# First mixer of a diffusion step: two convolution columns on GpSimd, smaller fill pieces and a later half of the recurrence

**Profiler page.** One profiled execution on the slowest core, in us unless ns is written; L12 is line 12 of the kernel. 1 busy time (PEld: TensorE's weight loads), 2 busy tenths in 40 slices (PEclk: granted clock), 3 DMA queues, 4 the chain that ended last, 5 costly groups with the idle time before them and its releaser, 6 DMA issues.

```text
span 1371.8 us, 17819 instructions; the slowest of 8 cores (1363.8 to 1371.8 us)
## 1 busy us (share of the span) xinstructions
PE 1227.7 (89%) x6753; PEld 576.7 (42%) x6870; DVE 434.9 (32%) x653; ACT 421.6 (31%) x601; POOL 105.9 (8%) x162
## 2 busy tenths in 40 slices
PE   0697999998678678998899999999998999999999
PEld 0243444444233234443444444444444544444444
DVE  0231212247773573521112343211234244211111
ACT  2441111137565864611111233111134245111100
POOL 1200000012201010011000000100000000100000
PEclk9898999999898689999999999999998899999999
DMA  9899745415232456379984305997613504995011
GB/s 180 177 167 171 116 86 92 93 13 115 62 66 53 79 94 123 62 122 171 171 153 78 59 1 86 168 174 142 121 32 123 93 4 72 166 169 97 8 59 57
DMA packets 27939, 139.79 MB, mean 102 GB/s; under 512 B 5072, under 2 KB 5328, under 8 KB 15952
## 3 DMA queue, kind: packets, MB, share of 16 engines
q0 software_dynamic: 22096, 121.12, 51.9%
q1 hardware_dynamic: 5760, 17.52, 3.7%
HBM read 251.33 MB, written 8.40 MB: 189 GB/s over the span
## 4 chain that ended last, share of the span: by engine, by line
PE 78%; DMA 8%; DVE 5%; ACT 5%; issue 4%; POOL 1%; DVEq 0%; ACTq 0%; POOLq 0%; SPq 0%
PE pp L355 42%; PE pp L421 22%; DMA RING<-wada 7%; PE pp L443 4%; PE pp L686 2%; PE pp L365 2%; ACT SCR L748 2%; PE pp L504 1%; PE pp L579 1%; ACT H L748 1%; PE pp L564 1%; DVE WD L979 1%; PE pp L567 1%; ACT WD L748 1%; PE pp L376 1%
## 5 line engine op out<-in xcount | busy, mean ns | idle before, releaser
L355 PE MATMUL pp<-H,RING 128*128 128x512 bf16 x2879 | 645.4, 383 | 20.5 <-ACT H L748 15.5
L355 PEld LDWEIGHTS pp<-H,RING 128*128 128x128 bf16 x2944 | 288.7, 99 | 368.9 <-issue 32.9
L748 ACT ACTIVATE SCR<-pp 128x512 f32<-128x512 f32 (+2 forms) x230 | 154.3, 673 | 557.2 <-PE pp L355 495.4
L421 PE MATMUL pp<-HID,WD 128*128 128x512 bf16 x1377 | 303.9, 379 | 1.8
L979 DVE TENSOR_TENSOR HID<-SCR,pp 128x512 bf16<-128x512 f32 x176 | 121.0, 687 | 474.0 <-PE pp L355 466.2
L421 PEld LDWEIGHTS pp<-HID,WD 128*128 128x128 bf16 x1408 | 137.1, 98 | 164.3
L982 DVE SCALAR_TENSOR_TENSOR X<-pp,COEF,X 128x512 f32<-128x512 f32 x96 | 72.1, 751 | 252.1 <-PE pp L421 221.0
L748 ACT ACTIVATE SCR<-X 128x512 bf16<-128x512 f32 (+1 forms) x96 | 58.8, 626 | 223.4 <-DVE X L982 194.4
L365 PE MATMUL pp<-SC,RING 128*128 128x1 bf16 x1152 | 34.6, 164 | 65.4 <-DMA RING<-wada 53.4
L748 ACT ACTIVATE H<-SCR,MOD,COEF 128x512 bf16<-128x512 f32 x96 | 71.7, 804 | 7.3 <-DVE SCR L979 7.2
L979 DVE TENSOR_TENSOR SCR<-X,SCR 128x512 f32<-128x512 f32 x96 | 62.3, 686 | 29.8 <-ACT SCR L748 29.7
(11 more groups left out here) (87 smaller groups left out, 561.5 us busy)
## 6 DMA issues: line engine op xcount, KB each, us to landing
RING<-wgu POOLq DMA_DIRECT2D x44, 1024.0 KB, 16.6
RING<-wada POOLq DMA_DIRECT2D x36, 1024.0 KB, 12.2
WD<-wdn POOLq DMA_DIRECT2D x44, 512.0 KB, 24.2
RING<-win POOLq DMA_DIRECT2D x5, 1024.0 KB, 8.9
X<-xin SPq DMA_DIRECT2D x2, 2048.0 KB, 12.8
RING<-wout POOLq DMA_DIRECT2D x4, 1024.0 KB, 9.1
yout<-X SPq DMA_DIRECT2D x16, 256.0 KB, 2.0
RING<-btab POOLq DMA_DIRECT2D x4, 896.0 KB, 8.2
```

The source lines that it names most:

```text
L355: ins = e.matmul(out, wv[:, k, cols], H[:, k, tk(t)], start=k == 0, stop=k == 7)
L421: ins = e.matmul(PS[4 + g % 2], WD[:, f, d * 128:(d + 1) * 128], HID[:, f, tk(t)], start=f == 0, stop=f == NF - 1)
L748: return e.activation(out=out, in_=in_, func=func, **kw)
```

**Old kernel.**

- time, median of 3: 1377.87 us (1376.58 to 1380.94)
- profiled execution: time, span of the slowest core: 1373.46 us, 1371.8 us
- busy in the span: TensorE, VectorE, ScalarE, GpSimd: 89%, 32%, 31%, 8%
- chain of waits: TensorE, DMA, VectorE, ScalarE: 78%, 8%, 5%, 5%
- mixer of the first layer, on the slowest core: from about 302 us to about 566 us; out_proj begins at 530 us

**Reference program.**

```python
def mix_ab(h, ...):
    q, k, v, xb, gb = jnp.split(h @ w_in, [...], axis=-1)      # each 512 wide
    q = rms_norm(q, q_g) * HEAD_DIM ** -0.5; k = rms_norm(k, k_g)   # per head of 64
    o = neighbourhood_attention(q, k, v, k_ctx, v_ctx, rpb)    # or context_attention
    xc = depthwise_conv_centred(xb, conv_w, conv_b)            # 4 taps along the positions
    r = sigmoid(block_diag(xc, w_r)); i = sigmoid(block_diag(xc, w_i))   # forward and backward
    a = exp(8 * r * log_sigmoid(lam)); u = sqrt(1 - a * a) * (i * xc)
    h_f = scan(h = a_f * h + u_f); h_b = the same, reversed
    y_b = (h_f + h_b) * gelu(gb)
    return concatenate([o, y_b]) @ w_out
```

**Modification.**

- The convolution of columns 2 and 3 leaves VectorE. VectorE only copies the projection out of PSUM (`xb_f32`), and GpSimd does the taps with products in a scratch tile and additions (`conv` in its program).
- The projection of column 2 of xb (`xb(2, ...)`) moves from ahead of the first attention items into the fill; all fill matmuls come in pieces of four.
- VectorE multiplies gates by the convolved input (`i_xc(0)` to `i_xc(3)`) behind the first q and k casts instead of ahead of them.
- q and k of units 5 and 6 are projected between the two halves of the attention, among the gate matmuls; unit 4 is normalised right after the first half.
- The results of two modulation slabs use other PSUM banks, and some waits follow the new order.

```diff
--- before.py
+++ after.py
@@ -82,19 +82,20 @@
 
-CONV0, CONV1 = (0, 7, 14, 22), (7, 14, 22, 30)
+CONV0, CONV1 = (0, 7, 14, 25), (7, 14, 25, 36)
 
 QK_PP = (3, 0, 3, 3, 3, 3, 3, 3)
 
-FILL = {1: [("ss", 2)], 3: [("q", 3, 0, 6)], 4: [("q", 3, 6, 8), ("k", 3, 0, 4)], 5: [("k", 3, 4, 8)], 8: [("ss", 3)],
-        10: [("xb", 0)], 11: [("xb", 1)],
-        18: [("q", 4, 0, 6)], 19: [("q", 4, 6, 8), ("k", 4, 0, 4)], 20: [("k", 4, 4, 8)], 23: [("ss", 4)],
-        25: [("q", 5, 0, 6)], 26: [("q", 5, 6, 8), ("k", 5, 0, 4)], 27: [("k", 5, 4, 8)],
-        28: [("q", 6, 0, 6)], 29: [("q", 6, 6, 8), ("k", 6, 0, 4)], 30: [("k", 6, 4, 8)], 33: [("ss", 6)],
-        34: [("q", 7, 0, 6)], 35: [("q", 7, 6, 8), ("k", 7, 0, 4)], 36: [("k", 7, 4, 8)], 39: [("ss", 7)],
-        43: [("ada", 3)], 47: [("ada", 4)], 51: [("ada", 5)]}
-
-NORMS_AT = {2: 2, 9: 3, 24: 4, 34: 6, 40: 7}
+FILL = {0: [("ss", 2)], 2: [("q", 3, 0, 4)], 3: [("q", 3, 4, 8)], 4: [("k", 3, 0, 4)], 5: [("k", 3, 4, 8)], 8: [("ss", 3)],
+        10: [("xb", 2, 0, 0, 4)], 11: [("xb", 2, 0, 4, 8)], 12: [("xb", 2, 1, 0, 4)], 13: [("xb", 2, 1, 4, 8)],
+        16: [("xb", 3, 0, 0, 4)], 17: [("xb", 3, 0, 4, 8)], 18: [("xb", 3, 1, 0, 4)], 19: [("xb", 3, 1, 4, 8)],
+        21: [("q", 4, 0, 4)], 22: [("q", 4, 4, 8)], 23: [("k", 4, 0, 4)], 24: [("k", 4, 4, 8)], 27: [("ss", 4)],
+        29: [("ss", 6)], 31: [("q", 7, 0, 4)], 32: [("q", 7, 4, 8)], 33: [("k", 7, 0, 4)], 34: [("k", 7, 4, 8)],
+        37: [("ss", 7)], 43: [("ada", 3)], 46: [("ada", 4)], 49: [("ada", 5)]}
+
+ADA_PS = {(0, 11): 4, (0, 14): 5}
+
+NORMS_AT = {1: 2, 9: 3, 30: 6, 38: 7}
 
...
@@ -362,7 +363,7 @@
                 for k in range(8):
-                    ins = e.matmul(PS[7][:, cc:cc + 1], w[:, k, cc * 128:(cc + 1) * 128], SC[:, k:k + 1],
+                    ins = e.matmul(PS[ADA_PS.get((l, s), 7)][:, cc:cc + 1], w[:, k, cc * 128:(cc + 1) * 128], SC[:, k:k + 1],
                                    start=k == 0, stop=k == 7)
@@ -448,14 +449,18 @@
 
-        def xb(j, t):
+        def xb(j, t, k0=0, k1=8):
             use = ("in", "S0" if j < 2 else "S1")
             filled(use)
             if j == 2:
-                q.wait_ge(s_sig, 8)
+                q.wait_ge(s_qrs, 7)
             if j == 3:
-                q.wait_ge(s_qrs, 7)
-            mm8(PS[(0, 2, 2, 6)[j] + t], slab(use), slice((j % 2) * 128, (j % 2) * 128 + 128), t, s_xbm)
+                q.wait_ge(s_xf, 1)
+            w, c0 = slab(use), (j % 2) * 128
+            for k in range(k0, k1):
+                ins = e.matmul(PS[(0, 2, 6, 6)[j] + t], w[:, k, c0:c0 + 128], H[:, k, tk(t)], start=k == 0, stop=k == 7)
+            if k1 == 8:
+                ins.then_inc(s_xbm, 1)
 
@@ -493,11 +498,9 @@
                 elif u == 4:
-                    q.wait_ge(s_cv, CONV1[3])
-                elif u in (3, 5, 7):
+                    q.wait_ge(s_xf, 2)
+                elif u in (3, 5, 6, 7):
                     q.wait_ge(s_qrs, 2 * (u - 1) + 1)
-                elif u == 6:
-                    q.wait_ge(s_adad, ADA_N[ADA_MIX[2]] + 1)
             c0 = half * 256 + (j % 2) * 128
@@ -547,7 +550,6 @@
                 q.wait_ge(s_qrs, 3)
-                q.wait_ge(s_cv, CONV1[2])
             if n in (J_END[1], J_END[1] + 1):
@@ -573,6 +575,8 @@
                 q.wait_ge(s_aob, ci - 1)
+            if n == J_END[1]:
+                q.wait_ge(s_adad, ADA_N[ADA_MIX[2]] + 1)
             q.wait_ge(s_ae, n + 1)
@@ -597,7 +601,7 @@
                     elif what[0] == "xb":
-                        xb(3, what[1])
+                        xb(*what[1:])
                     else:
@@ -638,8 +642,6 @@
             values(7)
-            xb(2, 0)
-            xb(2, 1)
             qk(1, 0)
@@ -655,12 +657,21 @@
             gates(9)
+            gates(10)
+            qk(5, 0, 0, 4)
+            gates(11)
+            qk(5, 0, 4, 8)
+            gates(12)
+            qk(5, 1, 0, 4)
+            gates(13)
+            qk(5, 1, 4, 8)
+            gates(14)
+            ada(*ADA_MIX[1])
+            gates(15)
+            ada(*ADA_MIX[2])
             qk_ss(5)
-            for m in range(10, 16):
-                gates(m)
-            q.wait_ge(s_qrs, 11)
-            ada(*ADA_MIX[1])
-            ada(*ADA_MIX[2])
+            qk(6, 0)
+            qk(6, 1)
             attention(J_END[1], J_END[3])
@@ -912,6 +923,7 @@
             attention(0, J_END[1])
+            qk_rs(4)
             for j in (2, 3):
@@ -1013,7 +1025,7 @@
             q.wait_ge(s_adam, n + 1)
-            tt_(MOD[:, l, j, c0:c0 + 4], PS[7][:, 0:4], par("b_ada", l * 72 + j * 8 + c0, 4), ALU.add).then_inc(s_adad, 1)
+            tt_(MOD[:, l, j, c0:c0 + 4], PS[ADA_PS.get((l, s), 7)][:, 0:4], par("b_ada", l * 72 + j * 8 + c0, 4), ALU.add).then_inc(s_adad, 1)
             if s % 6 == 3:
@@ -1102,18 +1114,12 @@
 
-            xp, xc = PP[(0, 1, 1, 3)[j]][:], XC[j % 2]
+
+            xp, xc = PP[j][:], XC[j]
             xs, cs = xp.rearrange("p (s t) -> p s t", s=4), xc.rearrange("p (s t) -> p s t", s=4)
             n = CONV1[j] - 8
-            if step == 0:
-                q.wait_ge(s_xbm, (3, 4, 6, 8)[j])
-                q.wait_ge(s_ui, 2 * (j - 1))
-                ts(xc, xp, par("conv_w", 4 + j), par("conv_b", j), ALU.mult, ALU.add).then_inc(s_cv, 1)
             if step == 1:
-                if j < 2:
-                    q.wait_ge(s_c0, j + 1)
-                else:
-                    q.wait_ge(s_cv, n + 1)
+                q.wait_ge(s_c0, j + 1)
                 w = par("conv_w", j)
@@ -1128,8 +1134,12 @@
                 q.wait_ge(s_cv, n + 7)
-                q.wait_ge(s_bdm, 4 * (j - 1))
-                e.tensor_copy(out=XCB[j % 2], in_=xc).then_inc(s_cv, 1)
+                e.tensor_copy(out=XCB[j], in_=xc).then_inc(s_cv, 1)
+
+        def xb_f32(j):
+            q.wait_ge(s_xbm, 2 * j + 2)
+            q.wait_ge(s_us, j - 1)
+            e.tensor_copy(out=T2[j - 2], in_=PP[3][:]).then_inc(s_xf, 1)
 
@@ -1147,6 +1157,7 @@
                 q.wait_ge(s_us, jd - 3)
+                q.wait_ge(s_cv, CONV1[jd - 2])
             if jd in (6, 7):
@@ -1223,86 +1234,80 @@
             qk_f32(0)
-            i_xc(0)
-            vout(4)
-            i_xc(1)
-            vout(5)
-            i_xc(2)
-            vout(6)
-            i_xc(3)
-            vout(7)
+            for tt in range(4, 8):
+                vout(tt)
             a_a(0)
             a_a(1)
+            qk_f32(1)
             a_a(2)
+            a_a(3)
             qk(0)
-            qk_f32(1)
-            a_a(3)
             qk_f32(2)
-            for step in range(4):
-                conv(2, step)
             qk(1)
 
+            i_xc(0)
+            i_xc(1)
             u_s(0)
+            qk(2)
             u_s(1)
-            qk(2)
             scan(0)
             divided(0)
+            qk_f32(3)
+            scan(1)
+            i_xc(2)
+            divided(1)
+            i_xc(3)
             u_s(2)
-            scan(1)
-            qk_f32(3)
-            divided(1)
             mixed(0)
+            qk(3)
             u_s(3)
             divided(2)
-            qk(3)
+            xb_f32(2)
             scan(2)
             divided(3)
-
-            for step in range(4):
-                conv(3, step)
+            scan(3)
             divided(4)
-            scan(3)
-            qk_f32(4)
+            xb_f32(3)
             mixed(1)
             divided(5)
+            qk_f32(4)
+            divided(6)
+            divided(7)
+
             qk(4)
-            divided(6)
-            qk_f32(5)
-            divided(7)
-
             i_xc(4)
             i_xc(5)
+            qk_f32(5)
             i_xc(6)
+            ada(*ADA_MIX[1])
             i_xc(7)
+            ada(*ADA_MIX[2])
             for jd in range(4, 8):
                 a_a(jd)
             qk(5)
-            ada(*ADA_MIX[1])
-            ada(*ADA_MIX[2])
+            qk_f32(6)
 
             u_s(4)
             u_s(5)
-            qk_f32(6)
             scan(4)
+            qk(6)
             divided(8)
-            qk(6)
+            scan(5)
             u_s(6)
-            scan(5)
             qk_f32(7)
             divided(9)
             mixed(2)
+            u_s(7)
+            qk(7)
             divided(10)
-            qk(7)
-            u_s(7)
             scan(6)
             divided(11)
-
             ada(*ADA_MIX[3])
             scan(7)
             divided(12)
             ada(*ADA_MIX[4])
+            mixed(3)
             divided(13)
-            mixed(3)
             ada(*ADA_MIX[5])
@@ -1399,6 +1404,32 @@
 
+        def conv(j):
+
+            xf, xc = T2[j - 2], XC[j % 2]
+            prod = T2[3]
+            xs, ps = xf.rearrange("p (s t) -> p s t", s=4), prod.rearrange("p (s t) -> p s t", s=4)
+            n = CONV0[j]
+            q.wait_ge(s_xf, j - 1)
+            q.wait_ge(s_ui, 2 * (j - 1))
+            q.wait_ge(s_us, 4)
```

(28 more changed lines are left out.)

**Outcome.** New time over old: 1.0028, so close to no change.

The changed kernel took 1382.75 us (median of 17 runs) against 1378.68 us before in the same comparison: ratio 1.0028, interval 1.0018 to 1.0037. It is slower by about 4 us. The prediction was 1363 us, range 1352 to 1378. All medians here are over every execution, while ratios and intervals leave out those in which the cores of a die showed a lower granted clock and a longer time.

The account below looks back on a forecast made before the run. The prediction held that in the first mixer TensorE is not the limit but waits for short chains over VectorE and ScalarE. Terms 6 - 2 + 10 gave 14 us gained, some perhaps lost to later weight loads: 1363 us, range 1352 to 1378.

Parts of the forecast that it names:

- of the 11 us about 6 survive in the first half: First half of attention: convolutions on GpSimd from about 385 us, unit 4 ready about 428, keeping about 6 of 11 us.
- The first items start 11 us earlier: Before the first attention item: column 2's convolution block (6.6 us) and four gate products (5.5 us) leave the path, about 11 us.
- Between the halves 2 us more: Between the attention halves: one more pair of ScalarE operations for unit 4 costs 2 us; the 32 moved matmuls are free.
- The second half 10 us less: Second half of attention: 54 us instead of 64, without the moved matmuls (about 7 us) and unit 6's late chain.
- The strongest way to slower: GpSimd's operations take twice as long, unit 4 comes 40 us later, time about 1400 us; slower overall was given 0.12.

**Why the prediction was wrong.**

**The main cause.** The two convolutions take GpSimd 41 us (43.8 us from their start at 403.4 us to the end of the squares behind them), and TensorE's sum for attention unit 4, which every later stage follows, waits 22.2 us for the squares:

```profile
424.51 0.60 PE L583 MATMUL pp<-SCR,HID 128*128 128x256 bf16 x4 [0.92 <-ACT SCR L759]
447.33 1.01 PE L514 MATMUL pp<-HID,BLK 128*128 128x512 bf16 x2 [22.22 <-POOL HID L1405]
```

With the convolutions back on VectorE and all the rest of the change kept, the kernel took 1372.4 us (ratio to the kernel before 0.9949, against 1.0028 for the full change): the move to GpSimd costs some 11 us, and the other parts together gain 7. The step of the prediction that failed is "of the 11 us about 6 survive in the first half": it put the start of GpSimd's chain 16 us too early. With the chain on GpSimd shortened by 7.5 us (a faster form of its products) and nothing reordered, the stage behind the wait came 7.6 us earlier. With the squares moved between the convolutions the stage came 19 us earlier, and the kernel went from a ratio of 1.0028 to 0.998.

**"The first items start 11 us earlier": they started 2.9 us earlier.** Two things went wrong in this term.

- The convolution of column 2 was taken at its full 6.6 us. But the normalisation behind it had a second operand: ScalarE's factor for unit 1. The timeline of ScalarE before shows it:

```profile
355.60 1.11 ACT L748 ACTIVATE SCR<-pp,SM 128x1024 f32<-128x1024 f32 x1
356.80 1.06 ACT L748 ACTIVATE SCR<-SCR 128x1024 f32<-128x1024 f32 x1
```

  It was ready at 357.86 us, and VectorE reached the normalisation at 361.15. Only 3.3 us could be gained unless the factor came earlier too. It came 1.3 us earlier after the change (54.97 us from the mixer's first projection, 56.27 before), so the normalisation started 4.5 us earlier; but it then ran beside GpSimd's squares and took 2.37 us instead of 0.75, which leaves the 2.9.
- The four products of gate and convolved input, 5.5 us, were counted as serial work. They lay for the most part in gaps: VectorE was copying values as TensorE produced them, every 1.7 to 2.2 us. Without the products the gaps are simply idle, as VectorE's timeline after shows (idle before each copy in brackets):

```profile
340.27 0.69 DVE L1113 COPY SCR<-pp 128x512 f32<-128x512 f32 x1 [1.47 <-PE pp L486]
342.43 0.69 DVE L1113 COPY HID<-pp 128x512 f32<-128x512 f32 x1 [1.47 <-PE pp L486]
344.16 0.69 DVE L1113 COPY HID<-pp 128x512 f32<-128x512 f32 x1 [1.03 <-PE pp L486]
344.76 1.60 DVE L991 TENSOR_TENSOR WD<-WD 128x1024 f32<-128x1024 f32 x1
```

  The operation behind them started 40.8 us after the mixer's first projection both before and after. With the old order of these operations put back, the first scores came at 59.0 us instead of 58.9 and the time was 1382.03 us, the changed kernel's ratio.

**"Of the 11 us about 6 survive in the first half": it became 15.5 us longer.** The length of the chain was right: 42 us were forecast for the two convolutions, 41.9 measured, and 1.9 for the squares. Its start was not. The forecast put the first scores 11 us earlier, at 352 us, let 13 of the 56 attention items pass at the first half's mean pace of 2.5 us, and so had the convolutions start at 385 us, 83.4 us after the mixer's first projection. They started at 403.4 us, 99.5 us after it. Of these 16 us, 8 are the gain at the first scores that did not come. The other 8 are the pace: 33 us were allowed from the first scores to the convolution, and it took 40.6. The projection of column 2 stands behind items 10 to 13. The mean pace puts the first of these places 25 us after the first scores. TensorE reached it after 31.0 us, and already in the kernel before, where a projection of column 3 stood behind item 10, after 29.6:

```profile
392.91 1.97 PE L355 MATMUL pp<-H,RING 128*128 128x512 bf16 x7 [0.22 <-issue]
```

In the changed kernel:

```profile
387.34 0.59 PE L514 MATMUL pp<-HID,BLK 128*128 128x512 bf16 x2 [2.21 <-POOL HID L1405]
...
391.49 1.01 PE L566 MATMUL pp<-RING,SB 128*128 128x256 bf16 x4 [1.88 <-ACT SCR L759]
...
393.80 1.89 PE L461 MATMUL pp<-H,RING 128*128 128x512 bf16 x4
...
400.73 1.03 PE L461 MATMUL pp<-H,RING 128*128 128x512 bf16 x4
```

The items ahead of it are slower than the mean because they wait for units 2 and 3 to be normalised (2.2 us for unit 2's factors at 371.76 us; 2.2 and 1.9 us for unit 3's squares and factors above). TensorE had no wait ahead of the projection itself: its pair of PSUM banks, read by ScalarE for unit 3 until 389.2 us, was free by then. Then come the four pieces, 7.9 us, and VectorE's copy, 1.7 us with the gaps around it. So the first half had no work left at 425 us and stood until the chain's end at 447; the forecast had the two meet at about 428.

**"Between the halves 2 us more":** 1.0 us on the slowest cores. The moved matmuls were close to free there, as said.

**"The second half 10 us less":** 63.3 us became 53.6. Right, and for the reasons given: TensorE's busy time there fell from 48.7 to 42.6 us without the moved matmuls, and its longest wait for VectorE, 4.9 us for unit 6's keys, fell to 0.6.

**The sum.** 14 us of gain were forecast as 6 less 2 plus 10. Measured on the slowest cores: 2.9 us gained at the start, 15.5 lost in the first half, 1.0 lost between, 9.7 gained in the second: 4 us lost. That this equals the 4.07 us of the times is partly luck: by the medians of the eight cores it is 2.9 gained, 17.0 lost, 1.2 lost and 8.9 gained, 6.4 us lost in the mixer, and no run shows where the rest went. The strongest way to slower had been named as a late unit 4, but through operations twice as slow. They were not slower than assumed in sum; the same wait came from a late start.

**What the list of GpSimd's work left out besides.** That engine also issues the weight loads in program order. With the squares moved alone, TensorE waited 6.0 to 9.4 us for a slab of modulation weights whose load stood behind the second convolution. With the load issued inside it this wait was gone and the output projection came 3.9 us earlier; the whole time did not separate the two kernels.

**What to carry to other kernels.**

Taking an operation off an engine gains at most the distance to the next operand's arrival: look up, for the instruction behind it, when each of its inputs was ready, and whether the work stood in a gap that another engine paced. When work moves to a slow, idle engine, sum its length, then find its start from the row that stood at the same place of the list in the old trace (29.6 us after the first scores here, where the mean pace gave 25), and list everything that stands behind it in that engine's program, small operations and load issues included. Small operations that others wait for belong ahead of the long ones.

**What the hardware showed beyond that.**

- On GpSimd a tensor_scalar with one scalar (multiply) over 128x1024 f32 took 2.83 us, one with two (multiply, add) 1.19 to 1.20 us undisturbed, over the same input tile; contiguous or cut rows made no difference (2.85 and 2.83). The Trainium skill, "GPSIMD Engine Reference", section 4.1, calls one-input elementwise work roughly line-rate on GpSimd and two-input work about 2x slower than VectorE. The two-scalar form agrees with the first; the one-scalar form does not, and was slower than the two-input addition (1.99 us, against 1.22 for VectorE's two-input operations).
- Of two overlapping operations of VectorE and GpSimd, the one that started second was often stretched. VectorE's normalisation took 2.37 us when it started 0.07 us behind GpSimd's squares of unit 1, and 0.75 us with GpSimd idle; the squares of unit 3 took 3.87 us when they started 0.18 us behind a scan of VectorE's, and those of unit 4 1.89 us with VectorE idle. VectorE:

```profile
359.02 2.37 DVE L994 SCALAR_TENSOR_TENSOR HID<-SCR,SM 128x512 bf16<-128x512 f32 x1 [0.27 <-ACT SCR L759]
361.31 0.74 DVE L994 SCALAR_TENSOR_TENSOR SCR<-SCR,PAR 128x512 f32<-128x512 f32 x1
383.15 2.35 DVE L1174 TENSOR_TENSOR_SCAN WD<-WD,PAR 128x1024 f32<-128x1024 f32 x1
407.29 2.61 DVE L1174 TENSOR_TENSOR_SCAN WD<-WD,PAR 128x1024 f32<-128x1024 f32 x1
```

  and GpSimd in the same stretch and later:

```profile
358.95 1.89 POOL L1405 TENSOR_TENSOR HID<-SCR 128x1024 bf16<-128x1024 f32 x1 [6.47 <-DVE SCR L1197]
383.33 3.87 POOL L1405 TENSOR_TENSOR HID<-SCR 128x1024 bf16<-128x1024 f32 x1 [22.48 <-DVE SCR L1197]
406.64 2.84 POOL L1423 TENSOR_SCALAR HID<-WD,PAR 128x1020 f32<-128x1020 f32 x1 [0.17 <-POOL WD L1416]
445.30 1.89 POOL L1405 TENSOR_TENSOR HID<-SCR 128x1024 bf16<-128x1024 f32 x1
```

  The Trainium skill, "GPSIMD Engine Reference", section 8, says that GpSimd shares its SBUF interfaces with VectorE and contends with VectorE instructions that run in a 2-port mode or have two SBUF inputs. The stretched pairs agree: the normalisation and the scan both read two tensors. The last scan fits less well: it started 0.65 us behind a one-scalar product of GpSimd and took 2.61 us, only 0.26 more than the scan above.
- TensorE's clock after the long wait. In the 22 us of waiting, with TensorE idle, the granted clock was 0.53 on average, that is near its lower level of 1.2 GHz, and the 32 matmuls of the gb projection behind it took 8.07 us. With the convolutions on VectorE TensorE did not idle there, the granted clock was 1.00 and the same 32 took 7.07. The window from 425 us on, and that behind it (columns: stretch, length, TensorE busy, granted clock, DMA share, GB/s):

```profile
425.00:447.00 22.00, 0.11 (x2) 0.53 0.25 48
448.00:456.00 8.00, 8.00 (x33) 0.87 0.73 150
```
